# Latent-attention queries in three tiles, rotated on 128 rows, with transfers that put the rotary rows in place

## The edit

The query weights are reordered so that the first tile of 128 rows has the rotary rows of all four heads and the next two have the plain rows of two heads each: three tiles of 128 rows instead of four of 96. ScalarE copies the first into a new tile `qrope`, the others by halves into rows 0 to 63 of `qh`. The rotation is one pass on 128 partitions. Transfers issued by ScalarE put the rotary rows of each head into `qh` and the rotated key rows into `kh`, in place of the copy on VectorE; the wait of TensorE for them is the same place as before, ahead of the attention scores. ScalarE waits for the rotation before it issues the query transfers, and its next work is the logarithm and exponential of a norm.

```diff
@@ tensor
-                def query(h):
-                    if h >= 2:
-                        pe.wait_ge(q_taken, L * HM + h - 1)
+                def query(t):
+                    if t == 2:
+                        pe.wait_ge(q_taken, L * 5 + 1)
                     for k in range(2):
-                        c0 = C_UQ + k * 384 + h * 96
-                        last = mm(ps[0:96, h % 2, 0:T], small[:, c0:c0 + 96], u[:, U_MQ + k, :],
-                                  start=(k == 0), stop=(k == 1))
+                        c0 = C_UQ + k * 384 + t * P
+                        last = mm(ps[:, t % 2, 0:T], small[:, c0:c0 + P], u[:, U_MQ + k, :], start=(k == 0), stop=(k == 1))
                     last.then_inc(q_ps, 1)
...
                 query(2)
-                query(3)
...
-                pe.wait_ge(q_taken, L * HM + HM)
+                pe.wait_ge(q_taken, L * 5 + 5)
                 for h in range(HM):
-                    last = mm(ps[h * ROPE:(h + 1) * ROPE, 5, 0:LAT], const[rrow, K_PERM + KR0:K_PERM + KR0 + ROPE],
-                              qh[rrow, h, CTX:T], start=True, stop=True)
+                    rows = slice(h * ROPE, (h + 1) * ROPE)
+                    last = mm(ps[rows, 5, 0:LAT], const[rows, K_PERM:K_PERM + ROPE], qrope[rows, CTX:T], start=True, stop=True)
...
-                pe.wait_ge(q_ready, L * 2 + 2)
...
-                pe.wait_ge(kh_rope, L + 1)
+                pe.wait_ge(q_in, (L + 1) * 16 * HM)
+                pe.wait_ge(kh_in, (L + 1) * 16 * HM)
@@ scalar
-                def take_query(h):
-                    act.wait_ge(q_ps, L * HM + h + 1)
-                    f(qh[0:96, h, :], ps[0:96, h % 2, 0:T], ACT.Copy).then_inc(q_taken, 1)
+                def take_query(pair):
+                    act.wait_ge(q_ps, L * 3 + pair + 2)
+                    for a, rows in enumerate(halves):
+                        f(qh[0:64, 2 * pair + a, :], ps[rows, (pair + 1) % 2, 0:T], ACT.Copy).then_inc(q_taken, 1)
+                act.wait_ge(q_ps, L * 3 + 1)
+                f(qrope[:], ps[:, 0, 0:T], ACT.Copy).then_inc(q_taken, 1)
                 take_query(0)
-                take_query(1)
...
-                take_query(2)
-                take_query(3)
+                take_query(1)
                 split_hi(L, N_WIN + 1)
                 act.wait_ge(parts_ps, L + 1)
                 f(sq_c[:, 0, :], ps[:, 7, 0:T], ACT.Copy).then_inc(parts_taken, 1)
+                act.wait_ge(kr_ready, L * 3 + 3)
+                for h in range(HM):
+                    act.dma_start(kh[rrow, h, :], kr[rrow, :]).then_inc(kh_in, 16)
+                act.wait_ge(q_ready, L + 1)
+                for h in range(HM):
+                    act.dma_start(qh[rrow, h, :], qrope[h * ROPE:(h + 1) * ROPE, :]).then_inc(q_in, 16)
                 act.wait_ge(qn_ready, L * 2 + 2)
@@ vector
-                nc.vector.tensor_copy(kh[rrow, :, :], over(kr[rrow, :], HM)).then_inc(kh_rope, 1)
                 split_lo(L, N_WIN + 1)
-                for hp in range(2):
-                    ret_probs(1 + hp)
-                    dve.wait_ge(rot_ps, L + 1)
-                    if hp:
-                        dve.wait_ge(q_ready, L * 2 + hp)
-                    q = qh[rrow, 2 * hp:2 * hp + 2, CTX:T]
-                    for a in range(2):
-                        h = 2 * hp + a
-                        tt(rt[rrow, a, :], ps[h * ROPE:(h + 1) * ROPE, 5, 0:LAT], sin, ALU.mult)
-                    step(tt(q, q, over(cos, 2), ALU.mult))
-                    tt(q, q, rt[rrow], ALU.add).then_inc(q_ready, 1)
+                ret_probs(1)
+                dve.wait_ge(rot_ps, L + 1)
+                q = qrope[:, CTX:T]
+                tt(rt[:, 0, :], ps[:, 5, 0:LAT], const[:, K_SIN:K_SIN + LAT], ALU.mult)
+                step(tt(q, q, const[:, K_COS:K_COS + LAT], ALU.mult))
+                tt(q, q, rt[:, 0, :], ALU.add).then_inc(q_ready, 1)
+                ret_probs(2)
```

More of the change, by code:

```diff
@@ L109 @@
 (K_U, K_L, K_SU, K_SL, K_BD, K_PF, K_PB, K_IP, K_IB, K_COS, K_SIN, K_PERM, K_PC, K_SEL, CONSTW) = \
-    [EARLY + w for w in columns(*[P] * 9, LAT, LAT, NOPE + ROPE, 2, HS)]
+    [EARLY + w for w in columns(*[P] * 9, LAT, LAT, ROPE, 2, HS)]
 U_RQ, U_RK, U_RV, U_MQ, U_CKV, U_KR, U_Z, U_G = 0, 2, 4, 6, 8, 9, 10, 14
@@ L248, in program @@
         kr_ready = sem("kr_ready")
-        kh_rope = sem("kh_rope")
+        kh_in = sem("kh_in")
+        q_in = sem("q_in")
         q_ps = sem("q_ps")
@@ L295, in program @@
         adac = sb("adac", [P, 512])
+        qrope = sb("qrope", [P, T])
         acc = sb("acc", [P, 2, BLK // 2])
@@ L882, in _ @@
                 rrow = slice(KR0, KR0 + ROPE)
-                mm(ps[rrow, 7, 0:LAT], const[rrow, K_PERM + KR0:K_PERM + KR0 + ROPE], u[rrow, U_KR, CTX:T],
+                mm(ps[rrow, 7, 0:LAT], const[rrow, K_PERM:K_PERM + ROPE], u[rrow, U_KR, CTX:T],
                    start=True, stop=True).then_inc(krot_ps, 1)
                 query(2)
-                query(3)
                 ada_block(L * 6 + 3, 2, 2)
@@ L1813, in _ @@
                 tt(kr[rrow, 256:512], kr[rrow, 256:512], rt[rrow, 0, :], ALU.add).then_inc(kr_ready, 1)
-                dve.wait_ge(kr_ready, L * 3 + 3)
-                dve.wait_ge(ssd_gated, L * 2 + 2)
-                nc.vector.tensor_copy(kh[rrow, :, :], over(kr[rrow, :], HM)).then_inc(kh_rope, 1)
                 split_lo(L, N_WIN + 1)
-                for hp in range(2):
-                    ret_probs(1 + hp)
-                    dve.wait_ge(rot_ps, L + 1)
-                    if hp:
-                        dve.wait_ge(q_ready, L * 2 + hp)
-                    q = qh[rrow, 2 * hp:2 * hp + 2, CTX:T]
-                    for a in range(2):
-                        h = 2 * hp + a
-                        tt(rt[rrow, a, :], ps[h * ROPE:(h + 1) * ROPE, 5, 0:LAT], sin, ALU.mult)
-                    step(tt(q, q, over(cos, 2), ALU.mult))
-                    tt(q, q, rt[rrow], ALU.add).then_inc(q_ready, 1)
+                ret_probs(1)
[5 more added lines that the diff above has]
+                ret_probs(2)
                 dve.wait_ge(ry_ps, L * 3 + 3)
@@ L2067, in constants @@
     ang = np.concatenate([ar, ar, ac, ac], 1).T
[L2068 to L2074, removed]
+    a[:, K_COS:K_COS + LAT] = np.tile(np.cos(ang), (HM, 1))
+    a[:, K_SIN:K_SIN + LAT] = np.tile(np.sin(ang), (HM, 1))
+    for g in range(0, P, ROPE):
+        for m in range(ROPE):
+            if m % half < half // 2:
+                a[g + m + half // 2, K_PERM + m] = -1.0
+            else:
+                a[g + m - half // 2, K_PERM + m] = 1.0
     a[:, K_BADA:K_BADA + DEPTH * 48] = b_ada
@@ L2139 @@
     h0r = arr(state_ret)[0].transpose(0, 1, 3, 2, 4).reshape(n, P, 256)
+    uq = arr(mla_w_uq).reshape(n, 2, P, HM, NOPE + ROPE)
     small = cat([
@@ L2145 @@
         h0s, h0r, arr(cache_mla_ckv)[0].transpose(0, 2, 1), kr,
-        arr(mla_w_uq).reshape(n, 2, P, 384).transpose(0, 2, 1, 3).reshape(n, P, 768),
+        cat([uq[..., NOPE:].reshape(n, 2, P, P), uq[..., :NOPE].reshape(n, 2, P, 2 * P)], axis=3)
+        .transpose(0, 2, 1, 3).reshape(n, P, 768),
         arr(mla_w_ukv).reshape(n, P, HM, 2, 64).transpose(0, 1, 3, 2, 4).reshape(n, P, 512)], axis=2)
```

## What the kernel has to compute

```
q = (q_c @ w_uq).reshape(b, L, H_MLA, NOPE_DIM + ROPE_DIM)      # 4 heads x (64 + 32)
q_nope, q_rope = q[..., :NOPE_DIM], q[..., NOPE_DIM:]
# latent tokens only:
q_rope = _apply_rope(q_rope, cos, sin)                           # t*cos + rot_half(t)*sin
kr_lat = _apply_rope(krope[:, :, None, :], cos, sin)[:, :, 0]
k = concat([k_nope per head, the same 32 rotary key rows for every head])
scores = q @ k, softmax, @ v
```

## Where the time went without the edit

| what | value |
|---|---|
| time, median of 3 (range) | 1023.32 us (1022.84 to 1026.65) |
| profiled execution, its time / its span | 1022.65 / 1020.8 us |
| granted clock, mean | 0.995 |
| PE, DVE, ACT, POOL busy | 97%, 71%, 44%, 10% |
| DMA, mean | 156 GB/s |
| chain that ended last | PE 84%, DVE 8%, ACT 3%, DMA 3% |

### Its profile

The page is one execution under the profiler, slowest core; times in us unless marked ns, Lnnn a source line. Parts: engine busy times, 40 slices in busy tenths (PEclk is TensorE's granted clock), DMA queues, the critical chain, the costliest instruction groups (busy, mean ns, idle before and its releaser), DMA issues.

```text
span 1020.8 us, 15786 instructions
## 1 busy us (share of the span) xinstructions
PE 989.5 (97%) x6264; PEld 910.2 (89%) x6264; DVE 729.1 (71%) x1243; ACT 449.4 (44%) x730; POOL 102.8 (10%) x99
## 2 busy tenths in 40 slices
PE   8999999999999999999999999999999999999995
PEld 4798894789999999999999889567999999999995
DVE  5697878878888879657678887896889555553333
ACT  3466556455333333333335665544643333333321
POOL 0003333003000000000001332300200000000000
PEclk9999999999999999999999999999999999999998
DMA  9842246225454554354442234541544333323331
GB/s 384 354 181 98 90 160 235 105 86 225 188 209 163 196 204 192 109 187 156 172 155 84 73 125 165 179 161 42 206 165 164 124 124 123 123 85 121 134 113 62
DMA packets 30681, 158.79 MB, mean 156 GB/s; under 512 B 3424, under 2 KB 4384, under 8 KB 20128
## 3 DMA queue, kind: packets, MB, share of 16 engines
q1 hardware_dynamic: 28896, 145.96, 39.3%
q10 hardware_dynamic: 1728, 12.06, 2.8%
HBM read 155.48 MB, written 2.52 MB: 155 GB/s over the span
## 4 chain that ended last, share of the span: by engine, by line
PE 84%; DVE 8%; ACT 3%; DMA 3%; issue 1%; ACTq 1%; POOL 0%; SPq 0%; DVEq 0%; POOLq 0%
PE ps L527 17%; PE ps L529 17%; PE ps L528 17%; PE ps L520 8%; PE ps L521 8%; PE ps L522 8%; DMA adas<-wada_dram 3%; DVE wlo L1421 2%; DVE v L1605 1%; PE ps L556 1%; ACT whi L1097 1%; PE ps L990 1%; ACTq L1147 1%; PE ps L969 1%; PE ps L788 1%
## 5 line engine op out<-in xcount | busy, mean ns | idle before, releaser
L527 PE MATMUL ps<-h_hi,whi 128*128 128x388 f32 x1040 | 355.7, 342 | 2.7 <-DVE wlo L1421 2.2
L529 PE MATMUL ps<-h_hi,wlo 128*128 128x386 f32 x1040 | 351.6, 338 | 0.0
L528 PE MATMUL ps<-h_lo,whi 128*128 128x384 f32 x1040 | 350.8, 337 | 0.0
L1421 DVE TENSOR_TENSOR wlo<-stage,whi 128x2048 fp32r<-128x2048 f32 (+2 forms) x106 | 219.5, 2071 | 104.0 <-ACT whi L1097 103.0
L1097 ACT ACTIVATE whi<-stage 128x2048 fp32r<-128x2048 f32 (+2 forms) x106 | 184.3, 1739 | 208.3 <-PE ps L529 129.3
L527 PEld LDWEIGHTS ps<-h_hi,whi 128*128 128x128 f32 x1040 | 195.3, 188 | 8.0 <-issue 6.8
L528 PEld LDWEIGHTS ps<-h_lo,whi 128*128 128x128 f32 x1040 | 196.3, 189 | 0.3
L529 PEld LDWEIGHTS ps<-h_hi,wlo 128*128 128x128 f32 x1040 | 195.3, 188 | 0.0
L520 PE MATMUL ps<-hid_hi,whi 128*128 128x384 f32 x352 | 118.4, 336 | 0.0
L522 PE MATMUL ps<-hid_hi,wlo 128*128 128x384 f32 x352 | 118.3, 336 | 0.0
L521 PE MATMUL ps<-hid_lo,whi 128*128 128x384 f32 x352 | 118.3, 336 | 0.0
(11 more groups left out here) (310 smaller groups left out, 1259.4 us busy)
## 6 DMA issues: line engine op xcount, KB each, us to landing
stage<-wf_dram SPq DMA_DIRECT2D x44, 1024.0 KB, 4.8
adas<-wada_dram SPq DMA_DIRECT2D x80, 512.0 KB, 5.8
stage<-wf_dram SPq DMA_DIRECT2D x32, 704.0 KB, 4.0
stage<-win_dram SPq DMA_DIRECT2D x18, 1024.0 KB, 4.8
stage<-wout_dram SPq DMA_DIRECT2D x8, 1024.0 KB, 6.1
adaf<-wada_dram ACTq DMA_DIRECT2D x6, 1024.0 KB, 15.4
small<-small_dram SPq DMA_DIRECT2D x2, 1202.5 KB, 10.8
stage<-win_dram ACTq DMA_DIRECT2D x2, 1024.0 KB, 13.6
```

What stands on the lines that cost most here:

```text
L527: mm(ps[0:rows, b, 0:TW], ah, row[:, 0:TW], start=(k == 0), stop=False)
L528: mm(ps[0:rows, b, 0:T], ah, low, start=False, stop=False)
L529: return mm(ps[0:rows, b, 0:TB], al, row[:, 0:TB], start=False, stop=(k == KD - 1))
L1421: tt(wlo[:, g % 2, 0:width], stage[:, g % 2, 0:width], whi[:, g % 2, 0:width].bitcast(F32), ALU.subtract)\
```

## A guess before measuring

The prediction took TensorE, paced by landings of modulation weights, as the bound in this stretch. Gain and transfer delay summed as -0.8 + 0.6 = -0.2 us, giving 1023.1 us, between 1020.3 and 1026.5.

## On the chip

The edit hardly moved the run time (+0.31%).

| | median, us (range, runs) | ratio to the kernel before, 95% interval |
|---|---|---|
| before | 1023.59 (1022.01 to 1026.65, 20) | |
| changed | 1026.98 (1024.67 to 1030.59, 20) | 1.0031 [1.0024, 1.0038] |

The change costs 3.4 us. No change was forecast, at 1023.1 us with a range up to 1026.5 us; the median lies above the range, though the ratio stays within the 0.5% to which the forecast gave a chance of 0.89. The profiled execution of the changed kernel is its longest, 1030.59 us, 3.6 us over its median: its trace shows where the time goes, but makes the loss look larger than it is.

A forecast was written before the change was run, and what follows sets the result against it.

The forecast's parts named there:

- What paces the stretch: From second latent-attention query group to first attention scores: TensorE waits twice for modulation-weight tiles landing, 6.39 and 6.30 us.
- the price of the transfers: Before the scores: eight small transfers per layer delay modulation tiles on shared DMA engines, 0.2 to 0.4 us per layer.
- The 0.8 us of gain: Before the second block-mean product: VectorE's next copy moves up, TensorE waits 0.39 us less; 0.8 us over two layers.
- The query work: Group at 161 us, between the two landings: three query tiles for four, about 1.41 us TensorE per layer, counted as nothing.
- ScalarE's issue time: Before the scores at 185 us: about 0.6 us per transfer, 2.3 us for each four, falling into ScalarE's idle time.
- The rival: Small transfers landing in 13.6 us put query rows 2.7 us after the scores could start: about 1028.7 us; slower 0.07.

## Looking back

### Why the prediction of no change was wrong

The main cause of the loss is the eight small transfers per layer. They take time on DMA engines that a stream of modulation weights, on which TensorE waits, keeps nearly full. With the transfers replaced by ScalarE copies at the same places, and all else of the change kept, the kernel took 1023.8 us beside 1023.79 us of the kernel before (ratio 1.000 [0.9989, 1.0011]). The old kernel with eight transfers of the same sizes added, which nothing in it needed, took 1027.99 us (ratio 1.0041 [1.0026, 1.0055]). The change as it is took 1026.98 us (1.0031 [1.0024, 1.0038]). That the transfers cost this is shown by these runs; that they do it through later tiles is read from the traces, which show it for a part of the loss, with a lower clock of TensorE beside it.

- **What paces the stretch: right.** The forecast said that TensorE waits twice per layer for a 512 KB tile of modulation weights, sent off only when TensorE frees a buffer, and that these landings set when the stretch ends. Two such landings per layer stand on the chain of the changed kernel too.
- **The step that failed is the price of the transfers.** The mechanism was named, "their 0.45 MB share the DMA engines with the modulation tiles on the chain", but put at 0.2 to 0.4 us per layer, 0.6 us in all. The change lost 3.4 us, and the transfers added to the old kernel lost 4.2 us. The small transfers took 4.6% of the 16 engines over 40 us in the first layer and 3.6% over 45 us in the second, 3.5 us together, and the engines had little idle time to give: in the kernel before they were 0.90 to 1.03 busy from 168 to 184 us and 0.82 to 1.04 busy from 656 to 672 us. In the traces the second landing of a tile, from its issue until its data are in place, grew from 6.30 to 9.26 us and from 6.69 to 8.32 us with the change, and to 6.78 and 8.50 us in the old kernel with the transfers added. The estimate had not been worked out from a rate. Three successive tiles on the old timeline were used at 164.60, 166.07 and 167.34 us, about 1.3 to 1.5 us for 512 KB; an estimate by that is 1.1 to 1.3 us per layer for 448 KB, 2.2 to 2.6 us in all, which is most of the loss.
- **What the forecast did not have: the clock.** In the trace of the changed kernel TensorE's clock is granted at 0.50 from 581 to 584 us, between the layers, and the work there takes 1.6 us longer; the trace of the kernel before has 1.00 there. The mean granted clock of all runs, 0.9948 beside 0.9954, makes that about 0.6 us of the 3.4 us, by estimate. Whether the later tiles bring the fall about is not shown.
- **The 0.8 us of gain did not show.** Less rotation on VectorE was to bring 0.4 us per layer. With copies in place of the transfers the kernel is level with the one before, with an interval of 1.1 us to either side, and at a mean granted clock lower by 0.0011, worth about 1.1 us by estimate; 0.8 us can neither be shown nor excluded. In the changed kernel VectorE was ready early, and waited 2.74 us for TensorE.
- **The query work: counting nothing agrees with the runs.** Three tiles instead of four spare TensorE about 1.3 us per layer (2.82 us for two tiles, 1.56 us for one), and TensorE then waits longer for the next tile, 2.58 us at 165.86 us of the changed kernel.
- **ScalarE's issue time: no harm of it is seen.** It issued four query transfers in 2.44 us and came to its logarithm at 175.4 instead of 170.8 us. The four query copies in place of the transfers held it for 2.15 us, to 174.3 us, and that kernel was level with the one before.
- **The rival, transfers landing after the scores could start: it did not happen.** The query transfers took 5.4 to 7.6 us, not 13.6 us, and were down over 6 us before the first scores of the first layer. What was late is the other traffic.

The Trainium skill, "DMA: Bandwidth & Descriptors", section "Issuing engines are not separate DMA queues", says that transfers started by different engines end up on the same 16 DMA engines and interleave. This case agrees: with 448 KB per layer on ScalarE's queue, the second landing on SyncE's queue was 1.6 and 3.0 us longer in the trace of the changed kernel, and 0.5 and 1.8 us longer in that of the old kernel with the transfers added.

### What to carry to other kernels

A transfer that takes work off an engine is free only where the DMA engines have idle time; look at their share in that very stretch, not at the mean of the span (156 GB/s here, while the stretch moved 310 to 430 GB/s). Where the share is near 1 and the chain goes through landings, price a transfer at its full time on the engines, its size over the rate at which neighbouring tiles land, whatever queue issues it. Here that gives 2.2 to 2.6 of the 3.4 us, so such a price can fall short. Work taken off an engine that then waits for the same stream brought nothing that could be measured; here copies on ScalarE, which had the time to spare, did the same placement at no measured cost.

### What the runs showed of the hardware

A wait of TensorE can cost twice, since its clock can fall after it. With four more key transfers per layer than the change has, TensorE, waiting for a tile until 177.08 us, stood idle for a whole microsecond (176 to 177 us) after two microseconds with 0.90 us of work. Within 178 to 179 us its clock fell to 0.50, the lower level of 1.2 GHz, and it rose again between 181 and 182 us; four matmul records of the key products that take 1.98 us at full clock took 3.25 us.

The fall does not need the transfers. With copies in place of all of them TensorE waited 2.19 us for a tile until 654.41 us, and its clock was granted at 0.50 from 655 to 657 us. Nor does the same wait always bring it: the kernel before waits 1.19 us for VectorE until 576.06 us and keeps 1.00, the changed kernel waits 1.19 us at the same place, until 580.26 us, and has 0.50 from 581 to 584 us. In the two stretches that the change touches, the changed kernel also waited and shows 1.00 throughout. What decides between these cases is not shown here.
